# Six gate groups beside the Hyena stage: split products in place of native float32 products

### What is the reference?

```python
def _hyena(hh, conv_w, conv_b, filt_params, skip, is_grid):
    L = hh.shape[1]
    filt = _hyena_filters(L, *filt_params)
    z = _short_conv(hh, conv_w, is_grid) + conv_b
    v, *gates = jnp.split(z, HY_ORDER + 1, axis=-1)
    y = v
    for n, gate in enumerate(gates):
        y = gate * _fft_long_conv(y, filt[:, n, 0], filt[:, n, 1], skip[n])
    return y
# IN_SIZES = ... + ((HY_ORDER + 1) * HY_WIDTH, N_BRANCH * D_MODEL)
# h = x @ w_in ; its last 3 * 2048 = 6144 columns are the merge gates (their
# sigmoid weighs the three branches); columns 3072 to 6143 of them are touched here
```

### What was edited?

Gate groups 6 to 11 become split groups. ScalarE rounds each weight chunk, GpSimd subtracts to make its low half, TensorE does three products for each tile. In group 6 the same two engines also make the halves of the moving operand: the low half in "mixed" and "level_masks", the high half in place over "moving". The ring slot is now given back by GpSimd, and TensorE's fill starts four steps behind that of ScalarE.

```diff
+        with nc.sbuf_tensor("mixed_halves", [P, 16, T], F32R) as self.mix_r:
+            pass
         self.mix = sb("mixed", 16, T)
...
+        with nc.sbuf_tensor("level_halves", [P, 14, T], F32R) as self.level_r:
+            pass
         self.level_own = sb("level_masks", 7, 512)
...
-        for n in range(12):
+        for n in range(6):
             gates(n, **whole)
+        for n in range(6, 12):
+            gates(n, high=lambda kc: self.xin_r[:, kc, 0:T], low=lambda kc: self.mix_r[:, kc, :] if kc < 12 else self.level_r[:, kc - 12, :])
...
+    for g in k.some("gates", *range(6, 12)):
+        halves_pool(k, g)
...
+def halves_tensor(k, g):
+    pe, s = k.nc.tensor, k.s
+    for name, index in g.before:
+        pe.wait_ge(*s.at("drained", name, index))
+    for kc in range(g.kchunks):
+        n, whi, wlo = halves(k, g, kc)
+        xhi, xlo, last = g.high(kc), g.low(kc), kc == g.kchunks - 1
+        pe.wait_ge(*s.at("low", n))
+        for m in range(4):
+            cols, first = slice(m * P, (m + 1) * P), kc == 0 and m % 2 == 0
+            pe.matmul(g.out[m], wlo[:, cols], xhi, start=first, stop=False, skip_group_check=True)
+            pe.matmul(g.out[m], whi[:, cols], xlo, start=False, stop=False, skip_group_check=True)
+            mm = pe.matmul(g.out[m], whi[:, cols], xhi, start=False, stop=last, skip_group_check=True)
+            if last:
+                mm.then_inc(*s.made("tensor_done", "summed", g.name, g.index, m))
+            elif m == 3:
+                mm.then_inc(*s.made("tensor_done", "halves_used", n))
+            if m % 2:
+                yield
+    s.mark("tensor_done", "halves_used", n)
+    for m in range(4):
+        yield
+
+def halves_scalar(k, g):
+    a, s = k.nc.scalar, k.s
+    for kc in range(g.kchunks):
+        n, whi, wlo = halves(k, g, kc)
+        if g.index == 6:
+            a.activation(g.low(kc), k.xin[:, kc, 0:T], ACT.Copy).then_inc(*s.made("scalar_done", "x_high", kc))
+        a.wait_ge(*s.at("weights", g.ring[kc]))
+        a.wait_ge(*s.at("halves_used", n - k.HALVES))
+        a.activation(whi, k.slot(g.ring[kc]), ACT.Copy).then_inc(*s.made("scalar_done", "high", n))
+        if g.index == 6:
+            a.wait_ge(*s.at("x_low", kc))
+            a.activation(g.high(kc), k.xin[:, kc, 0:T], ACT.Copy).then_inc(*s.made("scalar_done", "x_rounded", kc))
+        yield
+        yield
+    for m in range(4):
+        g.evacuate(k, g, m)
+        yield
+
+def halves_pool(k, g):
+    po, s = k.nc.gpsimd, k.s
+    for kc in range(g.kchunks):
+        n, whi, wlo = halves(k, g, kc)
+        if g.index == 6:
+            po.wait_ge(*s.at("x_high", kc))
+            po.tensor_tensor(g.low(kc), k.xin[:, kc, 0:T], g.low(kc).bitcast(F32), ALU.subtract).then_inc(*s.made("pool_done", "x_low", kc))
+        po.wait_ge(*s.at("high", n))
+        if g.index == 6:
+            po.wait_ge(*s.at("x_rounded", kc))
+        po.tensor_tensor(wlo, k.slot(g.ring[kc]), whi.bitcast(F32), ALU.subtract).then_inc(*s.made("pool_done", "low", n))
+        s.mark("pool_done", "ring_free", g.ring[kc])
+
+def pause():
+    for _ in range(4):
+        yield
+
-def hyena2(k, me, hyena, whole):
-    beside(hyena(k), hyena_shares(), [(whole(k, g), 36) for g in k.some("gates", *range(6, 12))])
+def hyena2(k, me, hyena, fill):
+    groups = [(fill(k, g), 36) for g in k.some("gates", *range(6, 12))]
+    beside(hyena(k), hyena_shares(), [(pause(), 4)] + groups if me == "tensor" else groups + [(pause(), 4)])
     barrier(k, me, "hyena")
...
-    hyena2(k, "tensor", hyena_tensor, whole_tensor)
+    hyena2(k, "tensor", hyena_tensor, halves_tensor)
...
-    hyena2(k, "scalar", hyena_scalar, whole_scalar)
+    hyena2(k, "scalar", hyena_scalar, halves_scalar)
```

### Where does the old version spend its time?

One profiled execution on the slowest core, in us unless ns is written; L12 is line 12 of the kernel. 1 busy time (PEld: TensorE's weight loads), 2 busy tenths in 40 slices (PEclk: granted clock), 3 DMA queues, 4 the chain that ended last, 5 costly groups with the idle time before them and its releaser, 6 DMA issues.

```text
span 4441.3 us, 69401 instructions
## 1 busy us (share of the span) xinstructions
PE 4123.8 (93%) x27680; PEld 3623.7 (82%) x27680; DVE 2705.0 (61%) x5161; ACT 1685.8 (38%) x3144; POOL 137.1 (3%) x148
## 2 busy tenths in 40 slices
PE   8988888999999999999879988889899998999998
PEld 7434368999999888899778888888556998999998
DVE  5667765765665566644656677775434757655654
ACT  4243344544444422242223344342001445444444
POOL 0000000000000000000011111220000000000000
PEclk9989899999999999998999999999889999999999
DMA  6732234666666588874632222223423754666664
GB/s 188 241 108 76 70 98 148 189 191 194 186 206 191 168 254 263 253 214 126 173 100 71 60 71 58 64 57 103 109 76 102 233 171 129 187 197 186 188 196 135
DMA packets 383152, 669.39 MB, mean 151 GB/s; under 512 B 43985, under 2 KB 77522, under 8 KB 382316
## 3 DMA queue, kind: packets, MB, share of 16 engines
q1 hardware_dynamic: 329280, 597.83, 44.9%
q10 hardware_dynamic: 53548, 67.12, 4.5%
HBM read 634.82 MB, written 29.41 MB: 150 GB/s over the span
## 4 chain that ended last, share of the span: by engine, by line
PE 53%; DVE 8%; issue 2%; ACT 2%; DMA 1%; ACTq 0%; POOL 0%; DVEq 0%; POOLq 0%
PE acc L637 9%; PE acc L595 9%; PE acc L596 8%; PE acc L597 8%; PE bank L595 2%; PE bank L596 2%; PE bank L597 2%; PE bank L1889 2%; PE bank L1880 2%; PE bank L1887 1%; PE bank L2390 1%; PE acc L1685 1%; ACT weights_hi L555 1%; PE acc L1437 1%; DVE arena L1719 0%
## 5 line engine op out<-in xcount | busy, mean ns | idle before, releaser
L570 DVE TENSOR_TENSOR weights_lo<-weights_ring,weights_hi 128x512 fp32r<-128x512 f32 x1600 | 1093.2, 691 | 874.4 <-ACT weights_hi L555 872.9
L555 ACT ACTIVATE weights_hi<-weights_ring 128x512 fp32r<-128x512 f32 x1600 | 992.6, 629 | 1060.1 <-PE acc L597 856.0
L596 PE MATMUL acc<-arena_halves,weights_hi 128*128 128x256 f32 (+2 forms) x3136 | 913.3, 291 | 0.0
L595 PE MATMUL acc<-arena_halves,weights_lo 128*128 128x256 f32 (+1 forms) x2944 | 858.0, 291 | 14.1 <-ACT weights_hi L555 8.9
L597 PE MATMUL acc<-arena_halves,weights_hi 128*128 128x256 f32 (+1 forms) x2944 | 857.1, 291 | 0.0
L595 PE MATMUL acc<-moving_halves,weights_lo 128*128 128x256 f32 (+1 forms) x2816 | 794.0, 282 | 53.9 <-DVE weights_lo L570 52.9
L597 PE MATMUL acc<-moving_halves,weights_hi 128*128 128x256 f32 (+1 forms) x2816 | 787.3, 280 | 0.0
L596 PE MATMUL acc<-moving_halves,weights_hi 128*128 128x256 f32 x2624 | 732.1, 279 | 0.0
L596 PEld LDWEIGHTS acc<-arena_halves,weights_hi 128*128 128x128 f32 x3136 | 591.1, 188 | 14.7
L637 PE MATMUL acc<-moving,weights_ring 128*128 128x256 f32 x2304 | 582.5, 398 | 21.8 <-ACT arena L758 11.1
L595 PEld LDWEIGHTS acc<-moving_halves,weights_lo 128*128 128x128 f32 x2816 | 535.4, 190 | 63.5 <-DVE weights_lo L570 41.5
(11 more groups left out here) (472 smaller groups left out, 4942.8 us busy)
## 6 DMA issues: line engine op xcount, KB each, us to landing
weights_ring<-in_w_in SPq DMA_DIRECT2D x624, 256.0 KB, 2.9
weights_ring<-in_w_ff SPq DMA_DIRECT2D x512, 256.0 KB, 3.0
weights_ring<-in_w_ada SPq DMA_DIRECT2D x384, 256.0 KB, 3.1
weights_ring<-in_w_up SPq DMA_DIRECT2D x256, 256.0 KB, 3.0
weights_ring<-in_w_down SPq DMA_DIRECT2D x256, 256.0 KB, 3.3
weights_ring<-in_w_out SPq DMA_DIRECT2D x128, 256.0 KB, 3.1
weights_ring<-in_w_branch SPq DMA_DIRECT2D x96, 256.0 KB, 3.4
s_state<-arena ACTq DMA_DIRECT2D x36, 256.0 KB, 3.3
```

The lines of the kernel that those rows point to most:

```text
L555: a.activation(whi, k.slot(g.ring[kc]), ACT.Copy).then_inc(*s.made("scalar_done", "high", n))
L570: v.tensor_tensor(wlo, k.slot(g.ring[kc]), whi.bitcast(F32), ALU.subtract).then_inc(*s.made("vector_done", "low", n))
L595: pe.matmul(g.out[m], wlo[:, cols], xhi, start=first, stop=False, skip_group_check=g.shared)
L596: pe.matmul(g.out[m], whi[:, cols], xlo, start=False, stop=False, skip_group_check=g.shared)
```

### How long did it take before?

| what | value |
|---|---|
| time, median of 3 runs | 4458.14 us (4455.52 to 4468.6) |
| profiled execution, its own time | 4442.62 us |
| its span in the profile | 4441.3 us |
| TensorE busy (PE) | 4123.8 us, 93% |
| VectorE busy (DVE) | 2705.0 us, 61% |
| ScalarE busy (ACT) | 1685.8 us, 38% |
| GpSimd busy (POOL) | 137.1 us, 3% |
| mean granted TensorE clock | 0.958 of full speed |

### Faster or slower?

Change in run time: +1.0%.

The changed kernel took 4512.58 us (median of 3 runs, 4494.81 to 4519.69) against 4458.14 us before. The ratio is 1.0105 with a 95% interval of 1.0079 to 1.0132: slower by about 1%. The forecast was 4456 us, with a range of 4436 to 4475: no clear change.

A forecast was written before the change was run, and what follows sets the result against it. In the Hyena stage it took VectorE's spectrum chains and the channel loads to bind, TensorE's fill elsewhere. Cheaper products -16, group 6 +7 and bubbles +7 summed to -2 us: 4456 us, range 4436 to 4475.

The forecast's parts named there:

- cheaper products: Hyena stage fill: 0.36 us less per weight chunk, 34 us of TensorE work over 96 chunks, 16 us won in 44 chunks.
- The failed step: GpSimd in the fill: about 1.12 us for a 128x512 pass, which just keeps up with TensorE's 1.37 us a chunk.
- VectorE's chain of nine instructions: Two spectrum chains: nine VectorE passes of 2.3 us each already bind, so some 20 fill chunks win nothing there.
- The late loads: Hyena channels: ScalarE, tied to TensorE's and GpSimd's progress, issues channel loads late, 0.5 us on each of 24 channels.
- Group 6: First split group: making the moving halves gives about 2.4 us a chunk, 38 us for 16 chunks against 30.5; +7 us.
- The bubbles between groups: Each group's end: ScalarE waits, stores, then starts a fresh chain of some 4 us; five or six cost 6 to 8 us.
- The clock: Hyena stage: TensorE's stalls lower its granted clock, costing a few us.
- The prediction's way to a slower kernel: Hyena stage: late channel loads plus slow clock would give 4473 us; slower by over 0.3% had chance 0.25.

### Why was the prediction wrong?

The main cause of the slowdown: the GpSimd passes that make the weights' low halves and VectorE's passes over SBUF hold each other up. All stage times here are those of the Hyena stage in one profiled execution, from VectorE's last write of the fill's operand to the last transpose of the output. With GpSimd doing 96 such passes whose results nobody awaited, the stage took 363.6 us; without any work on GpSimd, 331.9 us. That is 31.7 us, out of a stage that grew from 339.1 to 386.8 us. The loss of 47.7 us adds up from kernels in which one piece after another was taken out (with the first two channel loads issued ahead of the fill the stage took 379.7 us, with the operand's low half left out as well 368.3, without any work on GpSimd 331.9). The last two columns part the stage at the start of the last of the 24 convolution channels:

| piece | us in the stage | up to the last channel | behind it |
|---|---|---|---|
| the first two channel loads issued behind eight fill chunks | +7.1 | +6.0 | +1.1 |
| low half of the moving operand in group 6 | +11.4 | +10.6 | +0.8 |
| the weights' lows on GpSimd: 31.7 contention, 4.6 the wait for them | +36.4 | +15.9 | +20.5 |
| what remains of the change against the kernel before, cheaper products included | -7.2 | +7.7 | -14.9 |

**The failed step: GpSimd was priced by its own pass alone.** The prediction took 1.12 us for a 128x512 pass, found that it keeps up with TensorE's 1.37 us a chunk, and left VectorE's passes at their old length. The pass takes 1.27 us undisturbed and 1.57 us on the mean. As a link in the chain that matters little: with eight one-column memsets of 1.19 us together in place of each pass, and TensorE waiting for them, the stage took 336.5 us, 4.6 more than without GpSimd. What was missing is the other engine. A spectrum pass of VectorE with both inputs in SBUF went from 2.29 to as much as 3.35 us, and a channel pass from 481 to 964 ns on the mean; VectorE's busy time in the stage rose from 140.7 to 174.3 us with the same instructions. These passes are on the chain that ends last: the prediction itself had noted that VectorE's chain of nine instructions binds the spectrum steps, and drew from it only that cheaper products win nothing there. It was a place where the fill could do much harm. (It also took all nine for passes of 2.3 us. Six are; the step takes 16.5 us and not 21.) With GpSimd's idle passes alone the stage up to the last channel grew by 13.6 us, each of the two spectrum steps by 5.8 (16.5 to 22.3 us) and by 2.1 us each of the two places where three VectorE passes finish the filter taps.

The pattern of who is slowed: copies from PSUM stayed at 692 ns in every kernel, one-column memsets on GpSimd slowed nobody, and GpSimd's own pass reached 3.35 us, which is its 1.27 us and most of a VectorE pass of 2.29 us. So it looks like taking turns, not like sharing: the one that started second took its own time and the rest of the other's. The Trainium skill, page "SBUF — State Buffer", section "Who interferes with whom", says that a VectorE instruction with two SBUF inputs contends with a GpSimd instruction that reads SBUF, not with one that only writes it, and calls the ports that the two share an exclusive lock. The traces agree on the two inputs and on the lock, by the numbers above. That a GpSimd write is harmless they show for memsets of one column and 0.10 us only; a wide write was not run. And here VectorE instructions with one SBUF tile were slowed too: a channel's first pass (a tensor_scalar, its scalars in another SBUF tile) took 407 ns alone and 1072 ns on the mean where it met GpSimd, and a one-partition copy went from 0.68 to 1.66 us. Had the contention been counted in the channels and the spectrum steps, 25 us by the run with idle passes, the forecast would have been about 4481 us (an estimate), a slower kernel.

**The late loads.** The prediction saw that ScalarE's order could delay loads, but only by 0.5 us a channel and as the unlikely course. It missed that ScalarE's program has the constants and the channel loads behind eight chunks of 2.55 us: the first channel pass began 33.9 us into the stage, not 10.6. With the constants and the first two loads moved ahead of the fill it began at 10.3 us, but this was worth 7.1 us only, since the third load still stood behind the eight chunks (29.7 us into the stage, for 35.4 in the changed kernel and 12.1 before). No kernel had all its loads ahead of the fill, so what the late loads cost in all stays open.

**Group 6.** The prediction had its chain of halves at 2.4 us a chunk; it was 2.55 us. It priced this at 7 us of TensorE's time; leaving the operand's low half out gave 13.8 us alone and 11.4 us once the first two loads were ahead. The size was about two thirds of the real one, and the way the time is lost was another: 10.6 of the 11.4 us lie in the channels, whose third load, issued at 29.7 us, went out at 17.6 us with the low half left out.

**The saving held where the prediction looked for it.** It gave the cheaper products 16 of 34 us, all outside the channel loads and the spectrum steps. With GpSimd idle, the first two loads ahead and no operand lows, the stage behind the last channel's start was 14.9 us shorter than before, and the spectrum step took 16.5 us in both kernels, so this term is about right, whatever the waits between groups cost there already taken off. The whole stage came out only 7.2 us under the kernel before, though TensorE was busy 26.5 us less (313.8 to 287.3), because its part up to the last channel had grown by 7.7 us without any work on GpSimd. Most of that is one place: at the end of group 6 ScalarE waits for TensorE's sums with channel loads queued behind the wait, and two channels took 13.0 us in place of 6.8.

**The bubbles between groups.** The prediction expected 6 to 8 us for five or six of them, each from the fresh chain of ScalarE and GpSimd. The one in the channels cost 6.2 us (13.0 less 6.8) alone and without GpSimd, through the loads; what the others cost was not run apart.

**The clock.** The prediction's way to a slower kernel named a lower granted clock as well. It did fall, from 0.89 to 0.84 in the stage, but it was 0.87 in the run without GpSimd's work, whose stage was shorter than before. It goes with TensorE's idle time here; no run tests it by itself.

### What carries over to other kernels?

An idle engine is not free help: in these traces GpSimd passes that read SBUF stretched VectorE's passes that take their tiles from SBUF, those with two tiles and some with one, so count such a pass on both engines wherever VectorE is on the chain. Before moving fill work onto an engine that also issues a strand's loads, look where in its program order all of those loads come to stand, and not only the first. And a saving on the busiest engine counts only in the stretches where that engine ends the wait: here 26.5 us less of TensorE work gave 14.9 us behind the channels, and 7.7 us were lost again in them.

### What did the runs show of the hardware?

A VectorE pass of 128x2048 over two SBUF tiles was lengthened by 0.94 to 1.06 us when it started behind a GpSimd pass of 1.27 us, and a copy of one partition by 1024 elements within SBUF went from 0.68 to 1.66 us, so the length of the VectorE pass hardly matters: it loses about the rest of one GpSimd pass. A VectorE pass that started first kept its 2.29 us (at 3318.47 us of the changed kernel, where the GpSimd pass that came in on it took 1.99 us). Short passes suffer most, 481 to 1178 ns on the mean for a 128x252 channel pass.
